# Half-sized steps spread over the heads: a new order of the attention and convolution stage of a streaming encoder block

## The chip, the cores and the metric

One Trainium2 chip, 8 cores. Each core runs the same program on its own batch element; nothing is exchanged between cores. The metric is the time of one execution in microseconds, taken from the slowest of the 8 cores.

## What is computed

One residual block of a streaming encoder for x of 4096 positions by 1024 channels per core. Cut to what matters here (the channel mixing follows it and is not touched):

```python
z = h @ w_in + b_in                      # h = RMSNorm(x) * (1 + scale) + shift
q, k, v, glu_a, glu_b, gate_a, gate_b = jnp.split(z, splits, axis=-1)
a = chunked_rel_attention(q, k, v, rel_bias) @ w_attn_o   # 8 heads of 64, 9 chunks of 64 keys
u = glu_a * jax.nn.sigmoid(glu_b)
u = causal_dwconv(u, w_dw, b_dw)         # depthwise over positions, width 31, 512 channels
u = jax.nn.silu(layer_norm(u, g_ln, b_ln))
cb = u @ w_conv_o + b_conv_o
y = jax.nn.sigmoid(gate_a) * a + jax.nn.sigmoid(gate_b) * cb
x = x + gate * rms_norm(y @ w_mix_o)     # then the gated MLP with a width-3 convolution
```

## The kernel before, in words

The kernel is raw engine code in three stages, each a block with one instruction stream per engine, and a barrier between the stages. The first stage (up to about 247 us) makes h and u. The third (from about 854 us) makes the gates, the merge, the output projection and the MLP. The change touches only the middle stage, from 247 to 854 us, and one wait at the start of the third.

**The middle stage.** The positions are cut into 8 slots of 512 and 32 blocks of 128. Attention runs as 256 "heads", one for each block and each of 8 attention heads, numbered 0 to 255. One head n is: `sc`, scores of 128 queries against up to 640 keys on TensorE (L766, L769), then on VectorE the bias and the row minimum (L935), on ScalarE the exponential (L820, 640 columns from head 32 on, 128 to 512 before); after each second head SyncE issues one DMA transpose of the probabilities (L638); and `pv`, the product with V (L785), for head n - 8. Every fourth head has an `at` step on VectorE that normalises four heads (L940, L944). Two PSUM regions hold scores (head n waits for VectorE to have read head n - 2), three SBUF buffers P hold the probabilities of two heads each, and four PT their transposes.

Between the heads lie the other steps:

- `qk` and `v`: 12 projections for each slot t (8 for q and k, 4 for v), 8 matmuls of 512 columns each (L730, L735). ScalarE evicts q and k (L797, L800), VectorE v (L847). Slot t must be ready at head 32t.
- `cv`: 32 convolution steps, numbered m = 0 to 31 in two passes of 16. Each is 32 matmuls of 64 columns (L746) and one eviction on VectorE into y32 (L855). Their band matrices are built two steps ahead by `wb`: a load of 256 KB (L665), four copies on ScalarE (L809), four subtractions on GpSimd (L682).
- Layer norm of each pass: `bn` (64 statistics on VectorE, L864), `lnm` (sums, and one small matmul L752), `lnv` (variance on VectorE, a power on GpSimd, L691), `ap` (64 normalisations, in pass 0 all on GpSimd, L696, in pass 1 all on VectorE, L896).
- `si`: 16 steps per pass: a transpose on VectorE (L908), tanh on ScalarE (L827) and an affine step on GpSimd (L703), and the product (`silu`, L837) on VectorE, which is issued at the next `si`. The tanh of step m waits for the product of step m - 1.
- Loads of the third stage's weights into SBUF that the convolution has left: the gate weights in one DMA (L710, 4 MB as written in bf16) when the last convolution matmul is done, and the three output weights (L714, 4 MB as written) after the last `si`. Both are issued by GpSimd.

**What sets the order.** `att_schedule()` writes one list of steps, and each engine walks this one list and executes its own part of each step, waiting on semaphores where it needs another engine's result. So a step's place in the list is its place on every engine. Before, the list has one convolution programme for each slot (table `conv`) and deals its steps and the 12 projections of the next slot between the 32 heads. A prologue ahead of head 0 has the 12 projections of slot 0, seven `cv` and nine `wb`. The steps `qk`, `v`, `cv` and `lnm` take two PSUM banks in turn.

## Time and profile before

| what | us |
|---|---|
| median of 3 runs (2356.55 to 2597.99) | 2358.81 |
| the profiled execution | 2355.07 |
| its span, first to last instruction (slowest core) | 2353.5 |
| spans of the 8 cores | 2340.0 to 2353.5 |
| TensorE busy, share of the span | 1916.6 (81%) |
| VectorE, ScalarE, GpSimd busy | 1419.4, 1048.0, 435.7 |
| middle stage: first matmul, head 0's scores, last exponential | 254.97, 306.61, 820.7 |
| last product of the middle stage; first matmul of the third | 848.1, 861.4 |

Busy time is time in which an engine executes. An idle stretch is put down to the engine or DMA that ended it, as in "<-POOL sb_yv L703": released by GpSimd's write of yv at line 703. PE is TensorE, PEld its weight loads, DVE VectorE, ACT ScalarE, POOL GpSimd, SP SyncE, whose DMA issues stand as SPq. Matmuls overlap: one of 512 columns lasts 379 ns and eight in a row 1.89 us, so sums go by the length of a row of many.

### The profile page before, as it was taken

The numbers are of one execution on the slowest core, as the hardware profiler recorded it, in microseconds if no ns is written. First come the engines' busy times: TensorE is split into PE (matmuls) and PEld (weight loads), VectorE is DVE, ScalarE is ACT, GpSimd is POOL, SyncE is SP. The second block draws the span as 40 slices with busy tenths as digits, with TensorE's granted clock in tenths as the row PEclk, the third lists the DMA queues.
The fourth block names the chain that finished last, engine by engine and source line by source line (L and its number), as shares of the span: only waits on it lengthen the run. The fifth ranks groups of instructions, "written<-read, shape, count | busy, mean of one in ns | idle before, by whom it ended". The sixth has DMA issues, their size and how long they took to land.

```text
span 2353.5 us, 34710 instructions; the slowest of 8 cores (2340.0 to 2353.5 us)
## 1 busy us (share of the span) xinstructions
PE 1916.6 (81%) x10356; PEld 867.8 (37%) x10548; DVE 1419.4 (60%) x2816; ACT 1048.0 (45%) x1892; POOL 435.7 (19%) x578
## 2 busy tenths in 40 slices
PE   0568478578857739999997988989898989899898
PEld 0223233224422214444443433434343434344343
DVE  1566038476757814454443686776768585858584
ACT  1355366367734613333332453544435353536252
POOL 0222682926602100111100000000000000000000
PEclk9989799879977569999998999999999999999999
DMA  9995237567774896899988761212121221212111
GB/s 216 204 285 133 65 88 141 106 136 150 157 142 93 161 205 158 162 177 165 174 130 233 231 192 41 72 46 68 41 77 49 72 54 54 72 48 65 50 37 54
DMA packets 368631, 282.70 MB, mean 120 GB/s; under 512 B 294848, under 2 KB 326976, under 8 KB 364992
## 3 DMA queue, kind: packets, MB, share of 16 engines
q1 hardware_dynamic: 300400, 224.37, 36.6%
q0 software_dynamic: 68048, 56.10, 16.3%
q8 instruction: 88, 1.44, 0.3%
q14 instruction: 95, 0.78, 0.1%
HBM read 209.12 MB, written 67.63 MB: 118 GB/s over the span
## 4 chain that ended last, share of the span: by engine, by line
PE 43%; DVE 7%; DMA 5%; issue 5%; ACT 2%; POOL 1%; SPq 1%; DVEq 0%; ACTq 0%; POOLq 0%
PE ps_all L1346 15%; PE ps_all L1365 13%; PE ps_all L1281 8%; PE ps_all L1312 3%; DMA x1s<-sb_xbuf 3%; PE ps_all L1296 2%; PE ps_all L1299 2%; DVE sb_acc L1551 2%; DVE sb_acc L1546 1%; DVE sb_gbuf L1452 1%; DMA sb_xbuf<-x 1%; DVE sb_GP L1551 1%; POOL sb_nst L1241 1%; ACT sb_crep L1409 1%; DMA sb_h2T<-sb_crep 1%
## 5 line engine op out<-in xcount | busy, mean ns | idle before, releaser
L820 ACT ACTIVATE sb_P<-sb_sc,sb_mn 128x640 bf16<-128x640 f32 (+4 forms) x256 | 200.0, 791 | 149.6 <-DVE sb_mn L935 124.1
L1281 PE MATMUL ps_all<-sb_hC,sb_R 128*128 128x512 bf16 x1002 | 235.7, 386 | 20.4 <-DMA sb_hC<-hTs 19.2
L1346 PE MATMUL ps_all<-sb_h2T,sb_R 128*128 128x512 bf16 x753 | 176.5, 391 | 37.9 <-DVE sb_acc L1551 26.6
L935 DVE CUSTOM_DVE_ANT_1 sb_sc<-ps_all,sb_nbias 128x640 f32<-128x640 f32 x196 | 157.8, 818 | 65.6 <-ACT sb_P L820 37.6
L1346 PE MATMUL ps_all<-sb_xbuf,sb_R 128*128 128x512 bf16 x753 | 173.4, 387 | 27.8 <-DVE sb_acc L1551 17.7
L1365 PE MATMUL ps_all<-sb_R,sb_gbuf 128*128 128x512 bf16 x799 | 188.0, 379 | 0.9
L1427 ACT ACTIVATE sb_acc<-ps_all,sb_colv 128x512 f32<-128x512 f32 x236 | 182.6, 774 | 0.0
L1546 DVE SCALAR_TENSOR_TENSOR sb_acc<-ps_all,sb_colv,sb_acc 128x511 f32<-128x511 f32 x236 | 167.8, 743 | 8.0 <-ACT sb_acc L1427 6.6
L1423 ACT ACTIVATE sb_tail<-ps_all 128x2 f32<-128x2 f32 x352 | 60.5, 172 | 236.1 <-PE ps_all L1346 224.9
L1551 DVE SCALAR_TENSOR_TENSOR sb_acc<-ps_all,sb_colv,sb_acc 128x510 f32<-128x510 f32 x236 | 164.7, 739 | 0.0
L730 PE MATMUL ps_all<-sb_hB,sb_wqkv 128*128 128x512 bf16 x475 | 133.8, 429 | 36.1 <-DMA sb_hB<-hTs 25.6
L1388 ACT ACTIVATE sb_gbuf<-ps_all,sb_dv 128x512 f32<-128x512 f32 x128 | 81.1, 684 | 174.1 <-PE ps_all L1281 174.1
L459 PE MATMUL ps_all<-sb_hT,sb_wglu 128*128 128x512 bf16 x501 | 119.3, 399 | 45.9 <-DVE sb_hT L507 45.3
L682 POOL TENSOR_TENSOR sb_R<-sb_stg,sb_R 32x512 bf16<-32x512 f32 x128 | 147.3, 1151 | 45.2 <-ACT sb_R L809 38.4
L1281 PEld LDWEIGHTS ps_all<-sb_hC,sb_R 128*128 128x128 bf16 x1024 | 101.2, 99 | 143.8 <-issue 28.1
L1439 ACT ACTIVATE sb_junk<-ps_all 128x1024 bf16<-128x1024 f32 x32 | 32.8, 1024 | 259.0 <-PE ps_all L1365 259.0
L766 PE MATMUL ps_all<-sb_KT,sb_QT 64*128 64x512 bf16 (+3 forms) x224 | 75.5, 337 | 86.1 <-DVE sb_mn L935 85.2
L785 PE MATMUL ps_all<-sb_V,sb_PT 128*128 128x65 bf16 x1200 | 88.3, 208 | 49.0 <-DMA sb_PT<-sb_P 49.0
L1566 DVE TENSOR_SCALAR sb_nst<-sb_nst 128x1 f32<-128x1 f32 x32 | 4.9, 154 | 201.5 <-ACT sb_junk L1439 201.5
L1346 PEld LDWEIGHTS ps_all<-sb_h2T,sb_R 128*128 128x128 bf16 x768 | 76.0, 100 | 136.5 <-issue 54.4
L1346 PEld LDWEIGHTS ps_all<-sb_xbuf,sb_R 128*128 128x128 bf16 x768 | 75.8, 99 | 123.4 <-issue 39.0
L1312 PE MATMUL ps_all<-sb_R,sb_yT 128*128 128x512 bf16 x504 | 115.1, 379 | 1.9 <-DVE sb_obuf L1491 1.5
(170 smaller groups left out, 3327.1 us busy)
## 6 DMA issues: line engine op xcount, KB each, us to landing
sb_rbuf<-x1s SPq DMA_DIRECT2D x64, 512.0 KB, 3.6
sb_xa<-x SPq DMA_DIRECT2D x32, 512.0 KB, 5.8
sb_xbuf<-x SPq DMA_DIRECT2D x32, 512.0 KB, 5.8
x1s<-sb_xbuf SPq DMA_DIRECT2D x32, 512.0 KB, 7.6
out<-sb_rbuf SPq DMA_DIRECT2D x32, 512.0 KB, 2.6
wupb<-w_up POOLq DMA_DIRECT2D x16, 704.0 KB, 12.4
sb_R<-w_ada SPq DMA_DIRECT2D x8, 1024.0 KB, 18.2
hTs<-sb_hT SPq DMA_DIRECT2D x8, 1024.0 KB, 7.6
```

Of the source, the lines that this page charges most:

```text
L459: mm = pe.matmul(bank(2 * (u % 3) + half), lhsT=wglu[:, dc, half * 512 + i * 128:half * 512 + (i + 1) * 128], rhs=hT[s % 3][:, dc, :], sta ...
L682: o = pool.tensor_tensor(out=W[m % 2][r, :, 2:4, 32 * g:32 * g + 32], in0=stg[m % 2][r, :, :].rearrange("p g (t n) -> p g t n", t=2), in1= ...
L730: mm = pe.matmul(pb, lhsT=wqkv[:, dc, b * 128:(b + 1) * 128], rhs=hB[a % 2][:, dc, :], start=(dc == 0), stop=(dc == 7))
L820: act.activation(out=P[m % NP][:, (b % 2) * w:(b % 2 + 1) * w], in_=sc[n % NSC][:, 0:n1 + n2], func=AF.Exp, scale=-1.0, bias=mn[:, b:b + 1 ...
L935: dve.tensor_tensor_reduce(out=dst, in0=src, in1=table, op0=ALU.add, op1=ALU.min, scale=1.0, scalar=first, accum_out=low).then_inc(*S_dve. ...
L1281: mm = pe.matmul(bank(2 * (n % 2) + half), lhsT=wg[:, dc, half * D + b * 128:half * D + (b + 1) * 128], rhs=hC[a % 2][:, dc, :], start=(dc ...
L1312: mm = pe.matmul(bank(6 + half), lhsT=yT[a % 2][:, dc, b * 128:(b + 1) * 128], rhs=wmo[:, dc, half * 512:(half + 1) * 512], start=(dc == 0 ...
L1346: mm = pe.matmul(bank(2 * (n % 2) + half), lhsT=wup[c][:, dc, half, :], rhs=h2T[mt % 2][:, dc, :], start=(dc == 0), stop=(dc == 7))
L1365: mm = pe.matmul(bank(4 + 2 * (c % 2) + half), lhsT=pr[(22 * mt + cc) % NPR][:, c * 128:(c + 1) * 128], rhs=wdn[cc][:, half * 512:(half + ...
L1427: act.activation(out=a[:, half, :], in_=bank(2 * (n % 2) + half), func=AF.Identity, scale=w2, bias=b).then_inc(*up_act.tick(n, half))
L1546: dve.scalar_tensor_tensor(out=a[:, half, 1:TS], in0=bank(2 * (n % 2) + half)[:, 0:TS - 1], scalar=w[half][1], in1=a[:, half, 1:TS], op0=A ...
L1551: dve.scalar_tensor_tensor(out=a[:, half, 2:TS], in0=bank(2 * (n % 2) + half)[:, 0:TS - 2], scalar=w[half][0], in1=a[:, half, 2:TS], op0=A ...
```

## The change

It replaces the list of the middle stage, and splits three kinds of steps:

- A projection becomes two steps of 4 matmuls (`qk` and `q2`, `v` and `v2`) that accumulate in the same bank, at least one head apart; a `cv` becomes two steps of 16 matmuls (`cv`, `c2`). The evictions on VectorE become steps of their own one head later (`ve`, `ce`).
- Each step between the heads gets a place by a number, in units of heads: projections every 2.5 heads, `cv` every 4.2 heads in pass 0 (heads 0.6 to 45) and every 3.9 in pass 1 (106.6 to 168), statistics in 16 groups of four at 47.5 and 170.5, normalisations in 16 groups of four, `si` 20 heads long from 87.7 and 210.7.
- The normalisations are shared: in each pass GpSimd does 32 and VectorE 32. An `si` transpose waits for both.
- The prologue begins with both `wb` and holds five `cv` in place of seven; it uses four banks in turn, the heads two.
- The `at` step of four heads stands one head later.
- The gate weights are loaded in eight DMAs, with places from head 172 to 221, and the output weights in four, with places 234 to 246. Only the first gate load and the first output load wait on anything of their own.

```diff
+    def step(m, g):
+        p, q = m // 16, m % 16
+        at.extend([(g, ("cv", p, q)), (g + 1, ("c2", p, q)), (g + 2, ("ce", p, q))])
+        if m + 2 < 32:
+            at.append((g + 1.5, ("wb", (m + 2) // 16, (m + 2) % 16)))
+    for m in range(5, 16):
+        step(m, 0.6 + 4.2 * (m - 5))
+    for m in range(16, 32):
+        step(m, 106.6 + 3.9 * (m - 16))
+    for p, g in ((0, 47.5), (1, 170.5)):
+        at += [(g + 1.5 * k, ("bn", p, k)) for k in range(16)]
+        at += [(g + 25, ("lnm", p, 0)), (g + 27, ("lnv", p, 0))]
+        for k in range(4):
+            at += [(g + 35 + 5 * k + i, ("ap", p, 4 * k + i)) for i in range(4)]
+            at += [(g + 40.2 + 5 * k + 1.2 * i, ("si", p, 4 * k + i)) for i in range(4)]
+    at += [(172 + 7 * i, ("ld", i, 0)) for i in range(8)] + [(234 + 4 * i, ("ld", 8 + i, 0)) for i in range(4)]
...
-                    elif k == "ap" and a == 0:
-                        for i in range(8 * b, 8 * b + 8):
+                    elif k == "ap" and b % 4 < 2:
+                        for i in range(4 * b, 4 * b + 4):
...
-                    if k == "bn" and a == 1 and b == 0:
-                        pool.wait_ge(*cv_pe.at(1, 15))
-                        pool.dma_start(out=wg, in_=win_v[:, :, 2560:4608]).then_inc(*l_wg.tick(0))
+                    elif k == "ld":
+                        if a == 0:
+                            pool.wait_ge(*cv_pe.at(1, 15))
+                        if a == 8:
+                            pool.wait_ge(*si_tr.at(31))
+                        if a < 8:
+                            pool.dma_start(out=wg[:, a, :], in_=win_v[:, a, 2560:4608]).then_inc(*l_wg.tick(a))
...
-                        for dc in range(8):
+                        for dc in range(0, 4) if k == "qk" else range(4, 8):
...
-                        if a:
-                            dve.wait_ge(*ap_dve.at(2 * (b // 4) + 1))
-                        else:
-                            dve.wait_ge(*ap_pool.at(0, 2 * (b // 4) + 1))
+                        dve.wait_ge(*ap_dve.at(a, 4 * (b // 4) + 3))
+                        dve.wait_ge(*ap_pool.at(a, 4 * (b // 4) + 1))
```

How the order changes, at three places. First TensorE among heads 8 to 15, whose scores have 256 columns. Before (128x512 is a projection, 128x64 a convolution step, 128x65 a product):

```order
L769 MATMUL ps_all<-sb_KT,sb_QT 128x256
L785 MATMUL ps_all<-sb_V,sb_PT 128x65
L769 MATMUL ps_all<-sb_KT,sb_QT 128x256
L785 MATMUL ps_all<-sb_V,sb_PT 128x65
L730 MATMUL ps_all<-sb_hB,sb_wqkv 128x512 x8
L769 MATMUL ps_all<-sb_KT,sb_QT 128x256
L785 MATMUL ps_all<-sb_V,sb_PT 128x65
L746 MATMUL ps_all<-sb_R 128x64 x32
L769 MATMUL ps_all<-sb_KT,sb_QT 128x256
L785 MATMUL ps_all<-sb_V,sb_PT 128x65
```

And now:

```order
L795 MATMUL ps_all<-sb_KT,sb_QT 128x256
L811 MATMUL ps_all<-sb_V,sb_PT 128x65
L771 MATMUL ps_all<-sb_R 128x64 x16
L795 MATMUL ps_all<-sb_KT,sb_QT 128x256
L811 MATMUL ps_all<-sb_V,sb_PT 128x65
L771 MATMUL ps_all<-sb_R 128x64 x16
L750 MATMUL ps_all<-sb_hB,sb_wqkv 128x512 x4
L795 MATMUL ps_all<-sb_KT,sb_QT 128x256
L811 MATMUL ps_all<-sb_V,sb_PT 128x65
L750 MATMUL ps_all<-sb_hB,sb_wqkv 128x512 x4
L795 MATMUL ps_all<-sb_KT,sb_QT 128x256
```

Each block of 8 or 32 matmuls has become two of 4 or 16 with scores and a product of another head between them.

Second, GpSimd in pass 0, from the power of the layer norm (sb_ln) over the normalisations (128x128) to the affine steps (sb_yv). Before:

```order
L691 TENSOR_TENSOR sb_ln<-sb_ln,sb_mhalf 128x64 [waits m_ln_dve]
L696 TENSOR_SCALAR sb_R<-sb_R,sb_ln 128x128 [waits m_lnv_pool]
L696 TENSOR_SCALAR sb_R<-sb_R,sb_ln 128x128 x7
L661 DMA sb_hB<-hTs 128x4096 [waits m_v_pe]
L696 TENSOR_SCALAR sb_R<-sb_R,sb_ln 128x128 x56
L703 TENSOR_SCALAR sb_yv<-sb_yv,sb_dv 128x512 [waits m_si_tr,m_si_act] x7
```

And now:

```order
L699 TENSOR_TENSOR sb_ln<-sb_ln,sb_mhalf 128x64 [waits m_ln_dve]
L704 TENSOR_SCALAR sb_R<-sb_R,sb_ln 128x128 [waits m_lnv_pool]
L704 TENSOR_SCALAR sb_R<-sb_R,sb_ln 128x128 x11
L712 TENSOR_SCALAR sb_yv<-sb_yv,sb_dv 128x512 [waits m_si_tr,m_si_act]
L704 TENSOR_SCALAR sb_R<-sb_R,sb_ln 128x128 x4
L712 TENSOR_SCALAR sb_yv<-sb_yv,sb_dv 128x512 [waits m_si_tr,m_si_act] x3
L704 TENSOR_SCALAR sb_R<-sb_R,sb_ln 128x128 x4
L712 TENSOR_SCALAR sb_yv<-sb_yv,sb_dv 128x512 [waits m_si_tr,m_si_act]
```

All 64 normalisations stood ahead of the first affine step; now 12 do, and the other 20 of GpSimd's 32 lie between affine steps.

Third, GpSimd from the last convolution matrix of pass 1 to the end of the stage. Before:

```order
L682 TENSOR_TENSOR sb_R<-sb_stg,sb_R 32x8x2x32 x3
L710 DMA sb_R<-w_in 128x8x2048 [waits m_wb_pool,m_cv_pe]
L691 TENSOR_TENSOR sb_ln<-sb_ln,sb_mhalf 128x64 [waits m_ln_dve]
L703 TENSOR_SCALAR sb_yv<-sb_yv,sb_dv 128x512 [waits m_lnv_pool,m_si_tr,m_si_act]
L703 TENSOR_SCALAR sb_yv<-sb_yv,sb_dv 128x512 [waits m_si_tr,m_si_act] x15
L714 DMA sb_R<-w_attn_o 128x4x1024 [waits m_si_tr]
L714 DMA sb_R<-w_conv_o 128x4x1024
L714 DMA sb_R<-w_mix_o 128x8x1024
```

And now:

```order
L725 DMA sb_R<-w_in 128x2048 [waits m_wb_pool,m_cv_pe]
L725 DMA sb_R<-w_in 128x2048 x3
L699 TENSOR_TENSOR sb_ln<-sb_ln,sb_mhalf 128x64 [waits m_ln_dve]
L725 DMA sb_R<-w_in 128x2048 [waits m_lnv_pool]
L704 TENSOR_SCALAR sb_R<-sb_R,sb_ln 128x128 x8
L725 DMA sb_R<-w_in 128x2048
L704 TENSOR_SCALAR sb_R<-sb_R,sb_ln 128x128 x4
L712 TENSOR_SCALAR sb_yv<-sb_yv,sb_dv 128x512 [waits m_si_tr,m_si_act]
L704 TENSOR_SCALAR sb_R<-sb_R,sb_ln 128x128 x4
...
L712 TENSOR_SCALAR sb_yv<-sb_yv,sb_dv 128x512 [waits m_si_tr,m_si_act] x7
L728 DMA sb_R<-w_attn_o 128x4x1024 [waits m_si_tr]
L728 DMA sb_R<-w_conv_o 128x4x1024
L732 DMA sb_R<-w_mix_o 128x4x1024 x2
```

Of the eight gate loads (sb_R<-w_in) four stand in a row behind one wait, one behind the power, and three between normalisations and affine steps. The four output loads stand in a row behind one wait. GpSimd executes nothing of the heads themselves.

## Rows read from the trace of the kernel before

**Rows 1.** All engines by stretch of the middle stage: stretch, length, then busy us, clock, DMA.

```profile
306.60:424.20 117.60, 93.22 (x779) 44.48 (x793) 78.67 (x282) 76.22 (x120) 65.32 (x57) 0.91 0.56 120
424.20:489.00 64.80, 32.48 (x234) 13.64 (x237) 25.64 (x65) 25.85 (x35) 54.90 (x70) 0.76 0.44 91
489.00:528.50 39.50, 32.58 (x198) 12.92 (x201) 33.46 (x78) 26.77 (x35) 8.25 (x11) 0.78 0.81 170
528.50:630.90 102.40, 86.75 (x996) 45.72 (x1009) 69.84 (x159) 83.32 (x123) 69.78 (x69) 0.95 0.75 148
630.90:708.00 77.10, 46.33 (x357) 20.69 (x360) 47.21 (x160) 30.55 (x41) 7.16 (x6) 0.82 0.79 149
708.00:753.30 45.30, 31.03 (x171) 11.70 (x170) 33.92 (x111) 19.24 (x26) 9.24 (x2) 0.70 0.42 83
753.30:784.70 31.40, 24.43 (x180) 10.38 (x182) 29.83 (x70) 23.36 (x31) 6.66 (x9) 0.83 0.71 154
784.70:820.70 36.00, 26.48 (x191) 11.40 (x191) 30.42 (x76) 25.07 (x32) 7.35 (x10) 0.50 0.90 161
820.70:849.20 28.50, 1.82 (x28) 1.38 (x25) 1.19 (x5) 0.83 (x1) 0.00 (x0) 0.50 1.07 182
```

The columns are PE, PEld, DVE, ACT and POOL busy (instructions), the clock granted to PE, the busy share of the 16 DMA engines, and GB/s.

**Rows 2.** The same stretches, exponentials (L820) alone: their count numbers the heads.

```profile
306.60:424.20 117.60, 43.66 (x64) 0.91 0.56 120
424.20:489.00 64.80, 18.41 (x23) 0.76 0.44 91
```

**Rows 3.** Order of time on all engines around 450 to 479 us: start, length, engine, line.

```profile
435.81 40.46 POOL L696 TENSOR_SCALAR sb_R<-sb_R,sb_ln 128x128 f32<-128x128 f32 x52
...
477.13 0.69 DVE L837 SCALAR_TENSOR_TENSOR sb_uT<-sb_th,sb_yv 128x512 bf16<-128x512 f32 x1 [29.25 <-POOL sb_yv L703]
...
478.71 0.37 PE L766 MATMUL ps_all<-sb_KT,sb_QT 64*128 64x256 bf16 x1 [29.80 <-DVE sb_mn L935]
```

**Rows 4.** Groups by form, 306 to 822 us: count, busy us, mean ns, idle before.

```profile
L696 POOL TENSOR_SCALAR sb_R<-sb_R,sb_ln 128x128 f32<-128x128 f32 x64 | 49.8, 786 | 0.2 <-POOL sb_ln L691 0.2
L691 POOL TENSOR_TENSOR sb_ln<-sb_ln,sb_mhalf 128x64 f32<-128x64 f32 x2 | 21.1, 10570 | 107.3 <-DVE sb_ln L890 107.3
L896 DVE TENSOR_SCALAR sb_R<-sb_R,sb_ln 128x128 f32<-128x128 f32 x64 | 17.1, 342 | 7.7 <-POOL sb_ln L691 7.7
L864 DVE BATCH_NORM_STATS2 sb_bnst<-sb_R 128x6 f32<-128x128 f32 x128 | 26.3, 279 | 0.0
L908 DVE STREAM_TRANSPOSE sb_yv<-sb_R 128x512 f32<-128x512 f32 x32 | 22.6, 706 | 0.0
```

**Rows 5.** The gate load: DMA issues from 637 to 666 us, then ScalarE in order of time.

```profile
sb_R<-w_in POOLq DMA_DIRECT2D x1, 4096.0 KB, 30.6
```

```profile
668.38 0.83 ACT L820 ACTIVATE sb_P<-sb_sc,sb_mn 128x640 bf16<-128x640 f32 x1 [21.41 <-DMA sb_PT<-sb_P]
```

**Rows 6.** The output loads: DMA issues from 815 to 852 us, then order of time.

```profile
sb_R<-w_mix_o POOLq DMA_DIRECT2D x1, 2048.0 KB, 28.4
```

```profile
818.68 0.91 POOL L714 DMA_DIRECT2D sb_R<-w_mix_o  x1
...
842.99 0.71 PE L785 MATMUL ps_all<-sb_V,sb_PT 128*128 128x65 bf16 x10 [21.89 <-DMA sb_PT<-sb_P]
```

**Rows 7.** The prologue in order of time: GpSimd's matrices, TensorE's last steps.

```profile
263.18 4.76 POOL L682 TENSOR_TENSOR sb_R<-sb_stg,sb_R 32x512 bf16<-32x512 f32 x4 [13.57 <-ACT sb_R L809]
...
269.13 4.77 POOL L682 TENSOR_TENSOR sb_R<-sb_stg,sb_R 32x512 bf16<-32x512 f32 x4
```

```profile
303.84 1.11 PE L746 MATMUL ps_all<-sb_R 128*128 128x64 bf16 x32 [1.39 <-POOL sb_R L682]
304.79 1.89 PE L735 MATMUL ps_all<-sb_wqkv,sb_hB 128*128 128x512 bf16 x8
306.61 0.23 PE L769 MATMUL ps_all<-sb_KT,sb_QT 64*128 64x128 bf16 x1
```

**Rows 8.** VectorE in order of time: the first and last of nine products, 505 to 533 us.

```profile
506.27 0.65 DVE L837 SCALAR_TENSOR_TENSOR sb_uT<-sb_th,sb_yv 128x512 bf16<-128x512 f32 x1
...
532.49 0.69 DVE L837 SCALAR_TENSOR_TENSOR sb_uT<-sb_th,sb_yv 128x512 bf16<-128x512 f32 x1 [2.02 <-POOL sb_yv L703]
```

More of the change, by code:

```diff
@@ new lines, in att_schedule @@
+    at += [(172 + 7 * i, ("ld", i, 0)) for i in range(8)] + [(234 + 4 * i, ("ld", 8 + i, 0)) for i in range(4)]
+    order = [("wb", 0, 0), ("wb", 0, 1)]
+    proj = [("qk", 0, c) for c in (4, 5, 6, 7, 0, 1, 2, 3)] + [("v", 0, i) for i in range(4)]
+    for n, u in enumerate(proj):
+        if u[0] == "qk":
+            order += [u, ("q2",) + u[1:]]
+        else:
+            order += [u, ("v2",) + u[1:], ("ve",) + u[1:]]
+        if n % 2 == 1 and n < 10:
+            m = n // 2
+            order += [("cv", 0, m), ("c2", 0, m), ("ce", 0, m), ("wb", 0, m + 2)]
@@ L94, in att_schedule @@
+    at.sort(key=lambda e: e[0])
     pend = []
[L96 removed]
+    for n in range(256):
         order.append(("sc", n // 8, n % 8))
[L98 to L124 removed]
@@ L125, in att_schedule @@
-    for n in pend:
-        product(n)
-    return order
-def n_fill(t, conv):
-    return len(conv[t]) + (12 if t < NS else 0)
+        if n >= LAG:
+            m = n - LAG
+            order.append(("pv", m // 8, m % 8))
+            if m % 4 == 0 and m:
+                order.append(("at", (m - 1) // 8, (m - 1) % 8 // 4))
+        while at and at[0][0] < n + 1:
+            order.append(at.pop(0)[1])
+    for m in range(256 - LAG, 256):
+        order.append(("pv", m // 8, m % 8))
+        if m % 4 == 0:
+            order.append(("at", (m - 1) // 8, (m - 1) % 8 // 4))
@@ L134, in gate_schedule, with bank_uses @@
+    assert not at
+    return order + [("at", NB - 1, 1)]
+def bank_uses():
+    table, last, n = {}, {}, 0
+    uses = [u for u in AS if u[0] in ("qk", "v", "cv", "lnm")]
+    first = AS.index(("sc", 0, 0))
+    for u in uses:
+        i = (0, 4, 1, 6)[n % 4] if AS.index(u) < first else n % 2
+        n += 1
+        table[u] = (i, last.get(i))
+        last[i] = u
+    return table
 def gate_schedule():
@@ L182 @@
 GS, AS, CS = glu_schedule(), att_schedule(), last_schedule()
-RING = {u: n for n, u in enumerate(u for u in AS if u[0] in ("qk", "v", "cv", "lnm"))}
-RINGS = list(RING)
+RING = bank_uses()
 XUSE = {u: n for n, u in enumerate(u for u in CS if u[0] in ("dn", "nrm"))}
@@ L698, in b_pool @@
                         o.then_inc(*ap_pool.tick(a, b))
+                        before = ap_pool.at(a, b)
                     elif k == "si":
```

142 lines of the change are left out of this document (57 added, 85 removed).

## The prediction

> **What bounds the kernel now.** The order of reading: the table of stretches, the order of time where an engine's busy column falls, the groups by form for unit costs, and the DMA issues. I number the heads by the exponentials: 64 in the first stretch, 23 in the second [rows 2], and so on; the nine stretches of [rows 1] are heads 0-63, 64-86, 87-106, 107-159, 160-191, 192-209, 210-229, 230-255, and the tail. The reader is to see that no engine bounds the whole of the middle stage. TensorE does in heads 107-159 (86.75 of 102.4 us, ScalarE close with 83.32) and nearly in heads 0-63 (93.22 of 117.6). VectorE does in 210-229 (29.83 of 31.4). In the others nothing is busy enough: 64-86 take 64.8 us with TensorE at 32.48, 160-191 take 77.1 us with TensorE at 46.33 and VectorE at 47.21, and in the tail of 28.5 us the engines do next to nothing while the DMA share is 1.07 [rows 1].
>
> Three holes explain most of that. (a) At 448 us VectorE waits 29.25 us for the affine step of the first `si`, because GpSimd has a row of 52 normalisations ahead of it that runs 40.46 us; TensorE loses 29.80 us [rows 3]. (b) The gate load is in flight for 30.6 us and the transposes of the probabilities hardly move beside it; the next exponential waits 21.41 us for a P buffer [rows 5]. (c) The three output loads, the last issued at 818.7 and landing 28.4 us later, hold back the last transposes, and TensorE waits 21.89 us [rows 6]. A smaller one: in pass 1 VectorE waits 7.7 us for the power on GpSimd [rows 4].
>
> **Prologue.** Its pace is GpSimd's: one matrix every 269.13 - 263.18 = 5.95 us [rows 7]. Head 0 follows the seventh `cv` (303.84) and a `v`, at 306.61. Now only the fifth counts, 11.9 us earlier, but two `v` (0.95 us to the next step, then 1.8 us each by the same rows) follow it: 288.0 + 4.0 with the old start, the old 303.84 being 291.94 for the fifth. GpSimd also waited 13.57 us for the first copies on ScalarE, which stood behind a first K eviction; with the matrices first in the list I take 3.5 us off. Head 0's scores then stand at about 293: gain 14. Bounds: 10 (no earlier start) and 17.
>
> **Heads 0-63.** They keep their projections and statistics nearly (48 of 64 groups' worth, so 16 x 0.205 = 3.3 us leave VectorE, by 26.3 us for 128 [rows 4]), and take two more `cv` (1.1 us of TensorE each [rows 7], 4.8 of GpSimd). TensorE's floor is 93.2 + 2.2 = 95. The half steps matter here: a step of 1.89 us or 1.11 us ahead of the next scores no longer lets VectorE and ScalarE run dry. I take 105: gain 13. Bounds: 0 (117.6 stays) and 22 (the floor).
>
> **Heads 64-86.** Hole (a) goes. The power (10.57 us) plus GpSimd's eight normalisations (6.3) end some 17 us after `lnv` at head 74, and the first `si` is at 87.7, 13.7 heads or about 21 us later; it costs nothing, and VectorE's first normalisation at head 84 is late enough too. Without the stall (64.8 - 29.8 = 35.0) 4 `si` leave (4 x 1.31 us, transposes 0.71 and product 0.65 less their overlap of 0.05) and 16 statistics (3.3), 8 VectorE normalisations (8 x 0.267 = 2.1, from 17.1 for 64) and the layer-norm sums (about 3.5 with TensorE's wait) come in. I take 37: gain 28. Bounds: 20 and 30.
>
> **Heads 87-106, and again 210-229: what is given back.** All 16 `si` of a pass now stand in 20 heads, with normalisations on both engines between them. Where `si` are dense today, nine products span 532.49 - 506.27 = 26.2 us, 3.28 us a step [rows 8]: the loop product, tanh, affine step, product crosses three engines and VectorE walks it in order. Now GpSimd has 4 normalisations (3.14 us) between affine steps six and more times a pass. The part of the loop that covers them is a product and a tanh, some 1.7 us, so each adds about 1.45 us, two in every four steps: 4.0 us a step at most, 3.6 on the mean of what I expect for the first twelve, 3.2 for the last four: 12 x 3.6 + 4 x 3.2 = 56 us. Today these stretches take 39.5 and 31.4 [rows 1]: they lose 16 and 25. Bounds for a stretch: 47 (VectorE's own work: 33.46 busy + 4 `si` at 1.31 + 24 normalisations at 0.267 = 45, plus little) and 68.
>
> **Heads 107-159.** 14 `cv` and 20 projections as before, in halves. Floor 86.75 [rows 1]; I take 93: gain 9, bounds 0 and 15. The pace of the matrices (5.95 us for 3.9 heads) isn't reached.
>
> **Heads 160-191.** GpSimd's list has four gate loads in a row behind one wait, and GpSimd follows no heads: places 172 to 193 hold back nothing. So 4/8 of the load come at once, 15.3 us. Today 30.6 us cost 21.4, so 9.2 are covered by the P buffers and the lag of eight heads [rows 5]; 15.3 cost about 6. The layer norm of pass 1 moves out of this stretch. 77.1 - 21.4 + 6, less some 5 us for the layer norm and a steadier list, is 57: gain 20; bounds 12 and 25. The fifth to eighth piece come singly or in pairs (up to 7.6 us), under the cover of 9.2.
>
> **Heads 192-209.** Today 45.3, with the 7.7 us wait [rows 4], 64 normalisations (17.1) and the first `si`. Now the twelve projections, three groups of statistics, the layer norm and 8 normalisations: TensorE 31.03 today, so 31: gain 14; bounds 8 and 17.
>
> **Heads 230 to the end.** The four output loads stand in a row behind the last `si` transpose, at head 229.3, not 234 to 246. They are 4 MB as before, 30.6 us by the gate load. Heads go on for six or so, wait until the loads have landed, and then 19 heads follow at 1.15 us (their transposes alone want DMA: share 0.90 over 36 us for 26 heads is 1.25 with the stores [rows 1]) and 4 us for the last products: 32 + 22 + 4 = 58. Today 36.0 + 28.5 = 64.5: gain 6. Bounds: -8 (transposes crawl, or the seven `si` saved here don't show) and +22 (transposes get through at once, hole (c) is closed).
>
> **Sum.** 14 + 13 + 28 - 16 + 9 + 20 + 14 - 25 + 6 = 63 us. The profiled execution took 2355.07, span 2353.5, so 2292; the median of the runs shown is 3.7 us above it, so 2296. The first and third stages have no changed work and keep their time.
>
> **A rule against it.** The unit cost of GpSimd's normalisation is 786 ns with VectorE mostly idle, VectorE's 342 ns with GpSimd idle [rows 4]; today they never run side by side. By the Trainium skill ("SBUF — State Buffer", the list under the two sides of SBUF) VectorE and GpSimd share a port pair as an exclusive lock, held for a whole instruction, when VectorE is in a two-port mode or has two SBUF inputs. By that rule the shared normalisations would block each other. It is the second rival below, priced from rows; no row shows it either way.
>
> **The rivals.**
>
> 1. *Dense steps at the upper bound.* Pitch 4.0 us and more in both passes: 64 to 68 us each, 16 to 24 more than I take, total about 2316. For it: the 5.9 us gap that one of today's steps has inside [rows 8]'s 26.2 us, and the gate loads that now land beside pass 1's stores. Against: VectorE's own work is only 45.
> 2. *The port.* A VectorE normalisation beside one of GpSimd waits half of 786 ns on average: 64 x 0.39 = 25 us at most, and the same for GpSimd: 2296 + 25 = 2321. Against: the products, with two SBUF inputs, took 0.65 to 0.69 us everywhere [rows 8].
> 3. *Better than I think.* The half steps bring the projections to their floors (9 + 6 more), dense steps go at VectorE's 47 (18 more), and the tail closes (16 more): about 2250.
> 4. *Slower.* One mechanism: the dense `si` loop, in 32 steps between heads 87-106 and 210-229. With everything else as above, it uses up the gain when a step takes 3.5 + 63/32 = 5.5 us, and at 6 us the time is 2296 + 32 x 2.5 = 2376. It would need a normalisation row in front of every affine step and a late store as well. The longest single gap today is about 5.9 us, so a step can cost that, but not every step.
> 5. *The loads do spread.* If I misread the list and the pieces keep their places, (b) and (c) vanish wholly: 6 + 22 - 6 = 22 better, about 2274. The order of GpSimd's list speaks against it.
>
> **Chances.** My forecast with its own range (2275 to 2311): 0.48. Rivals 1 and 2: 0.13 and 0.09, both mostly within 2%. Rival 3: 0.12; rival 5: 0.08; rival 4: 0.04; the rest, 0.06, is a mixture without a single cause near no change. The boundary is 2% of the median, 47 us, about what a measurement of this kernel can tell from no change: 2312 and 2406. Faster by over 2%: 0.48 + 0.12 + 0.08 + a little of 1 and 2 = 0.70. Slower by over 2%: 0.03. Within 2%: 0.27. The range for 8 in 10 takes in rivals 1, 2 and 5, and the better part of 3: 2258 to 2338.
>
> **What would show each step.** Head 0's scores near 293. No wait of VectorE over 5 us near head 88. Products of `si` 3.2 to 4 us apart in two clusters, with VectorE waiting for GpSimd's yv there more than today. Four gate loads issued within 4 us when the last `cv` ends, and a wait of ScalarE or TensorE for PT of 4 to 8 us. Four output loads issued right behind head 229, a wait for PT of some 20 to 25 us in the middle of the last 26 heads, and a tail after the last exponential of about 5 us in place of 28.5. The forecast is wrong if the dense steps run at VectorE's own work (better), if VectorE's normalisations last much more than 342 ns (worse), or if projections in halves leave heads 0-63 and 107-159 as long as they are.

## The result and the profile after

The changed kernel takes 2342.9 us (median of 5 runs), the one before 2358.81: 0.9936 of its time (95% interval 0.9919 to 0.9953), a gain of about 15 us where 63 were forecast. Some executions run in a slower state of the chip (here one of 2574.07 us), and ratios leave them out. In the profiled executions it is 2341.42 against 2355.07, and the whole gain lies in the middle stage: the third stage's first matmul starts at 848.1 in place of 861.4 us, 13.3 earlier.

The table of stretches, cut at the same heads as [rows 1]; the columns are the same.

```profile
296.50:415.70 119.20, 99.50 (x841) 44.55 (x855) 76.31 (x256) 78.97 (x125) 63.79 (x64) 0.86 0.63 131
415.70:454.80 39.10, 34.19 (x235) 13.07 (x237) 28.97 (x92) 23.63 (x32) 19.99 (x13) 0.91 0.69 123
454.80:511.20 56.40, 33.62 (x224) 13.61 (x228) 46.30 (x110) 31.13 (x41) 29.58 (x37) 0.76 0.60 129
511.20:626.70 115.50, 89.74 (x956) 44.11 (x971) 66.97 (x156) 83.44 (x122) 68.33 (x67) 0.93 0.69 127
626.70:687.30 60.60, 47.84 (x349) 19.03 (x354) 44.50 (x146) 30.78 (x42) 6.09 (x8) 0.84 0.83 157
687.30:718.60 31.30, 26.40 (x194) 10.47 (x195) 22.75 (x69) 18.63 (x26) 18.81 (x12) 0.97 0.83 126
718.60:777.20 58.60, 32.35 (x169) 11.46 (x172) 46.60 (x110) 29.45 (x38) 34.88 (x45) 0.57 0.75 138
777.20:828.70 51.50, 25.91 (x178) 10.69 (x178) 22.75 (x64) 20.23 (x26) 1.19 (x2) 0.50 1.04 170
828.70:848.20 19.50, 2.20 (x32) 1.91 (x33) 3.05 (x14) 0.70 (x1) 1.98 (x3) 0.50 0.56 149
```

Side by side, with heads 0-63 counted from head 0's scores (306.6 before, 295.3 after) and the last line up to the third stage's first matmul:

| stretch | before | forecast | after | miss |
|---|---|---|---|---|
| head 0's scores at | 306.6 | 293 | 295.3 | 2 |
| heads 0-63 | 117.6 | 105 | 120.4 | 15 |
| heads 64-86 | 64.8 | 37 | 39.1 | 2 |
| heads 87-106 | 39.5 | 56 | 56.4 | 0 |
| heads 107-159 | 102.4 | 93 | 115.5 | 22 |
| heads 160-191 | 77.1 | 57 | 60.6 | 4 |
| heads 192-209 | 45.3 | 31 | 31.3 | 0 |
| heads 210-229 | 31.4 | 56 | 58.6 | 3 |
| head 230 to the third stage | 76.7 | 70.6 | 70.9 | 0 |

The last forecast is the 58 us of the prediction and the 12.60 us that the third stage's first matmul waits for its input before the change.

38 of the 50 us that are missing lie in the two stretches where projections and convolutions stand between the heads. Both became longer, though the kernel does no more matmul work there than forecast. In heads 107-159 TensorE is busy 3.0 us more than before and the stretch is 13.1 us longer: mostly it waits. Waits of heads 107-159 (511 to 627 us): who waits, its line, for whom; us in total, times, longest.

```profile
DVE sb_sc L959 <- PE ps_all L795: 39.3, 26, 4.4
...
PE ps_all L757 <- DVE sb_V L873: 6.2, 4, 2.1
PE ps_all L750 <- ACT sb_QT L823: 6.1, 2, 3.8
...
PE ps_all L750 <- ACT sb_KT L826: 3.5, 3, 1.9
PE ps_all L750 <- DVE sb_R L881: 3.3, 3, 1.9
PE ps_all L757 <- DVE sb_R L881: 3.1, 2, 1.9
PE ps_all L771 <- ACT sb_QT L823: 2.6, 2, 1.6
```

And the kernel before, in its heads 107-159:

```profile
DVE sb_sc L935 <- PE ps_all L769: 11.6, 7, 3.0
PE ps_all L766 <- DVE sb_mn L935: 7.5, 7, 3.6
...
PE ps_all L730 <- ACT sb_QT L797: 3.3, 2, 1.8
...
PE ps_all L746 <- POOL sb_R L682: 2.6, 3, 1.2
...
PE ps_all L730 <- ACT sb_KT L800: 1.2, 1, 1.2
```

The step matmuls (L750, L757 projections, L771 convolution) wait for evictions of the steps before them: 26.4 us with the two small rows not shown (0.9 and 0.7), 4.5 before. 14.2 of these wait for VectorE's evictions (L873, L881), 12.2 for ScalarE's (L823, L826). Behind each stand the next scores, so VectorE's wait for scores has grown from 11.6 to 39.3. Two other waits of TensorE have nearly gone, that for VectorE's row minimum (7.5 before, 0.4 after) and that for the band matrices (2.6, none after), so that of 22 us of new waits some 10 show as idle time of TensorE. One such case in order of time:

```profile
562.39 0.64 PE L771 MATMUL ps_all<-sb_R 128*128 128x64 bf16 x16
...
564.48 0.82 DVE L959 CUSTOM_DVE_ANT_1 sb_sc<-ps_all,sb_nbias 128x640 f32<-128x640 f32 x1 [1.14 <-PE ps_all L795]
...
565.92 1.02 DVE L881 SCALAR_TENSOR_TENSOR sb_R<-ps_all,sb_bdwt 128x512 f32<-128x512 f32 x1
566.72 0.69 ACT L826 ACTIVATE sb_KT<-ps_all,sb_colv 128x512 bf16<-128x512 f32 x1
566.78 0.82 DVE L959 CUSTOM_DVE_ANT_1 sb_sc<-ps_all,sb_nbias 128x640 f32<-128x640 f32 x1
...
567.09 1.02 PE L750 MATMUL ps_all<-sb_hB,sb_wqkv 128*128 128x512 bf16 x4 [1.94 <-DVE sb_R L881]
```

The second half of a convolution step is through at 563.0. Its eviction starts at 565.9, since VectorE's list has another head and an `at` step ahead of it, and the first half of the step after next, which takes the same bank, waits for it until 567.1. VectorE idles 1.14 us in between, waiting for scores behind TensorE.

The other places, as forecast or not. The exponential waits once for the gate load's sake, and twice for the output loads' sake:

```profile
655.56 1.55 ACT L846 ACTIVATE sb_P<-sb_sc,sb_mn 128x640 bf16<-128x640 f32 x2 [5.89 <-DMA sb_PT<-sb_P]
802.28 1.55 ACT L846 ACTIVATE sb_P<-sb_sc,sb_mn 128x640 bf16<-128x640 f32 x2 [19.16 <-DMA sb_PT<-sb_P]
809.91 1.55 ACT L846 ACTIVATE sb_P<-sb_sc,sb_mn 128x640 bf16<-128x640 f32 x2 [6.08 <-DMA sb_PT<-sb_P]
```

The first four gate pieces stand in a row, as the order had it, and the normalisations have their new unit costs (groups by form, 296 to 830 us):

```profile
639.16 2.16 POOL L725 DMA_DIRECT2D sb_R<-w_in  x4 [8.37 <-PE ps_all L771]
```

```profile
L704 POOL TENSOR_SCALAR sb_R<-sb_R,sb_ln 128x128 f32<-128x128 f32 x64 | 53.1, 838 | 0.4 <-POOL sb_ln L699 0.2
L863 DVE SCALAR_TENSOR_TENSOR sb_uT<-sb_th,sb_yv 128x512 bf16<-128x512 f32 x32 | 22.5, 702 | 20.7 <-POOL sb_yv L712 14.9 <-DMA uts<-sb_uT 5.6
L922 DVE TENSOR_SCALAR sb_R<-sb_R,sb_ln 128x128 f32<-128x128 f32 x64 | 19.7, 377 | 0.0
```

### The profile page after: what moved, and what is told of

Its sections match the earlier page's. It is cut to its first block, busy times and chain, and to the rows that moved or that the text cites. A ratio compares the mean times of both kernels' runs of the same rounds, so it can differ in the third digit from the quotient of the medians.

```text
span 2339.9 us, 34778 instructions; the slowest of 8 cores (2323.2 to 2339.9 us)
## 1 busy us (share of the span) xinstructions
PE 1941.4 (83%) x10355; PEld 864.3 (37%) x10548; DVE 1424.1 (61%) x2816; ACT 1050.6 (45%) x1892; POOL 442.9 (19%) x586
## 4 chain that ended last, share of the span: by engine, by line
PE 42%; DVE 8%; issue 6%; DMA 5%; ACT 2%; POOL 1%; SPq 1%; DVEq 0%; ACTq 0%; POOLq 0%
PE ps_all L1370 14%; PE ps_all L1389 13%; PE ps_all L1305 8%; PE ps_all L1336 3%; DMA x1s<-sb_xbuf 3%; PE ps_all L1320 2%; PE ps_all L1323 2%; DVE sb_acc L1575 2%; DVE sb_acc L1570 1%; DVE sb_gbuf L1476 1%; DVE sb_GP L1575 1%; DMA sb_xbuf<-x 1%; POOL sb_nst L1265 1%; ACT sb_crep L1433 1%; DVE sb_GP L1570 1%
## 5 line engine op out<-in xcount | busy, mean ns | idle before, releaser
L959 DVE CUSTOM_DVE_ANT_1 sb_sc<-ps_all,sb_nbias 128x640 f32<-128x640 f32 x196 | 158.6, 817 | 102.0 <-PE ps_all L795 66.2
L750 PE MATMUL ps_all<-sb_hB,sb_wqkv 128*128 128x512 bf16 x475 | 145.2, 435 | 49.5 <-DMA sb_hB<-hTs 23.3
L469 PE MATMUL ps_all<-sb_hT,sb_wglu 128*128 128x512 bf16 x501 | 127.2, 418 | 42.8 <-DVE sb_hT L517 42.0
L1494 DVE SCALAR_TENSOR_TENSOR sb_gbuf<-sb_gbuf,ps_all 128x512 f32<-128x512 f32 x64 | 44.0, 687 | 120.7 <-PE ps_all L1323 108.4
```

What stands on the lines that cost most here:

```text
L469: mm = pe.matmul(bank(2 * (u % 3) + half), lhsT=wglu[:, dc, half * 512 + i * 128:half * 512 + (i + 1) * 128], rhs=hT[s % 3][:, dc, :], sta ...
L750: mm = pe.matmul(pb, lhsT=wqkv[:, dc, b * 128:(b + 1) * 128], rhs=hB[a % 2][:, dc, :], start=(dc == 0), stop=(dc == 7))
L959: dve.tensor_tensor_reduce(out=dst, in0=src, in1=table, op0=ALU.add, op1=ALU.min, scale=1.0, scalar=first, accum_out=low).then_inc(*S_dve. ...
```

## The experiments

The theory after the result: a step holds one of two PSUM banks from its first matmul to its eviction; halves one head apart and evictions two heads behind hold it longer, the step after next waits for the bank, and the heads' scores wait behind that step. One rival: the halving itself costs TensorE time (more switches of weights between heads). Another: it is the clock. A third: what was forecast for the loads and the dense `si` is off as well, and the table above hides it. Each ratio below is to the kernel before, timed again beside the experiment (medians 2353 to 2362 us); kernels of different experiments are compared by these ratios.

**e1_bank_by_kind.** Projections take one bank, convolutions and `lnm` the other.

```diff
-        i = (0, 4, 1, 6)[n % 4] if AS.index(u) < first else n % 2
+        i = (0, 4, 1, 6)[n % 4] if AS.index(u) < first else int(u[0] in ("qk", "v"))
```

> One edit to the changed kernel: among the heads the convolution steps and the layer-norm sums always take bank 0 and the projections always bank 1, in place of the two banks in turn. Theory A (the half steps hold a bank for two to three heads, and with two banks strictly in turn TensorE waits at the next first half for an eviction that stands late in VectorE's or ScalarE's list): TensorE's waits at the first halves (26 us in heads 107-159, some 11 in heads 0-63) fall to under 8 in all, VectorE's waits for scores fall with them, and the time is 2318 to 2325. Theory B (the halves cost TensorE itself, by filling and draining twice): no change, 2340 to 2346. Theory C (too many steps of ScalarE and VectorE stand between exponentials, banks are no matter): waits at first halves go, waits of VectorE for ScalarE grow by as much, 2338 to 2346.

Measured: 2390.51 us, ratio 1.0145 (1.0125 to 1.0165). Heads 107-159 take 125.7 us and heads 0-63 129.0. All three forecasts missed: theory A had the waits fall and the time go down to 2318 to 2325, and both rose.

```profile
DVE sb_sc L959 <- PE ps_all L795: 49.1, 25, 4.8
...
PE ps_all L750 <- ACT sb_QT L823: 14.7, 4, 5.4
PE ps_all L757 <- DVE sb_V L873: 10.7, 6, 2.4
...
PE ps_all L750 <- ACT sb_KT L826: 5.8, 4, 2.4
```

A projection now waits for the projection right before it, 2.5 heads earlier, and no longer for the step before the last. The waits for evictions in heads 107-159 are 31.9 us in place of 26.4, and 25.9 in place of 12.3 in heads 0-63. So the order in which steps take the banks matters, and less distance between the uses of a bank makes it worse. What a third bank among the heads would give was not tried.

**e2_whole_steps, e3_evict_early, e5_evict_late_whole.** Half steps and late evictions, taken apart. The places of a projection and of a convolution step, shortened:

```diff
 # the change
 at += [(g, u), (g + 1, q2 or v2)];  at.append((g + 2, ve));  at.extend([(g, cv), (g + 1, c2), (g + 2, ce)])
 # e2: whole steps, evictions at once
+at += [(g, u), (g, q2 or v2)];      at.append((g, ve));      at.extend([(g, cv), (g, c2), (g, ce)])
 # e3: half steps, evictions right behind the second half
+at += [(g, u), (g + 1, q2 or v2)];  at.append((g + 1, ve));  at.extend([(g, cv), (g + 1, c2), (g + 1, ce)])
 # e5: whole steps, evictions two heads behind
+at += [(g, u), (g, q2 or v2)];      at.append((g + 2, ve));  at.extend([(g, cv), (g, c2), (g + 2, ce)])
```

> One edit to the changed kernel: both halves of a projection or convolution step, and its eviction, stand at the first half's place again (whole steps, the new places otherwise). Theory A (bank held too long): a step holds its bank for less than a head, TensorE's bank waits fall as in the kernel before (some 5 us in heads 107-159), heads 107-159 take about 100 us as before and not 115, heads 0-63 some 108: 2318 to 2326. Theory B (a split costs TensorE about 0.1 us a projection and 0.2 us a convolution step): 10 us less at most, 2332 to 2336. If the halves help as I predicted blind, 2350 or more.

> One edit to the changed kernel: VectorE's evictions stand directly behind the second half, at the same head, and not one head later; halves and banks in turn stay. Theory A: TensorE's waits for VectorE's evictions at first halves (13 us in heads 107-159) shrink by more than half, those for ScalarE's evictions (12 us, untouched by the edit) stay: 2332 to 2338. Rival (the late place keeps VectorE from waiting for the second half, and that is worth more): 2345 to 2355.

> The changed kernel with both halves of each projection and convolution step at the first half's place, but VectorE's evictions left where the change puts them, two heads later. It parts the split of the matmuls from the time a bank is held. Theory A (held banks): the projections to q and k give their bank back at once, v and convolution steps hold it as long as in the changed kernel: TensorE's waits for VectorE's evictions in heads 107-159 stay at 12 us or more, those for ScalarE's go: 2330 to 2340. Theory B (the split itself): as fast as the whole steps with early evictions, 2317 to 2323.

Measured: e2 2320.19, e3 2330.20 and e5 2347.67 us. On the slowest core of each (times in us; waits of TensorE for evictions in heads 107-159, by the engine that evicts):

| kernel | ratio (95%) | heads 0-63 | heads 107-159 | waits for VectorE, ScalarE |
|---|---|---|---|---|
| before, whole, at once | 1 | 114.4 | 102.4 | 0, 4.5 |
| after, half, late | 0.9936 (0.9919 to 0.9953) | 119.2 | 115.5 | 14.2, 12.2 |
| e5, whole, late | 0.9943 (0.9920 to 0.9966) | 120.7 | 118.2 | 16.2, 3.5 |
| e3, half, early | 0.9885 (0.9865 to 0.9904) | 111.4 | 107.3 | 1.2, 16.6 |
| e2, whole, early | 0.9849 (0.9832 to 0.9866) | 106.8 | 101.8 | 0, 6.0 |

Heads 0-63 are counted here from the first exponential to the 65th in every kernel. The rows of heads 107-159, e2, e3 and e5 in turn, their limits rounded to 0.1 us:

```profile
497.70:599.50 101.80, 87.71 (x971) 45.34 (x971) 66.74 (x155) 82.52 (x120) 68.23 (x67) 0.93 0.77 143
```

```profile
501.00:608.40 107.40, 90.32 (x965) 43.58 (x965) 66.98 (x156) 83.57 (x122) 68.30 (x67) 0.92 0.65 136
```

```profile
511.40:629.60 118.20, 96.36 (x973) 46.89 (x971) 66.32 (x156) 83.13 (x120) 68.22 (x67) 0.87 0.65 125
```

and e5's largest waits for evictions there:

```profile
DVE sb_sc L959 <- PE ps_all L795: 41.0, 21, 5.2
...
PE ps_all L757 <- DVE sb_V L873: 6.8, 4, 2.1
...
PE ps_all L750 <- DVE sb_R L881: 4.8, 3, 1.9
```

The same on all 8 cores, since one core can be off by some us. Each core's heads are counted by its own exponentials; the numbers are medians in us, with the least and the most of the 8 for heads 107-159:

| stretch | before | after (half, late) | e5 (whole, late) | e3 (half, early) | e2 (whole, early) |
|---|---|---|---|---|---|
| heads 0-63 | 114.1 | 118.5 | 121.2 | 113.9 | 108.4 |
| heads 64-86 | | 38.7 | 42.2 | 39.6 | 42.5 |
| heads 107-159 | 102.5 (102.0 to 104.3) | 117.3 (115.5 to 119.8) | 114.4 (112.7 to 118.2) | 107.5 (106.4 to 109.8) | 100.1 (97.3 to 101.8) |
| heads 192-209 | | 29.3 | 33.3 | 29.8 | 33.1 |

The two causes separate. A late eviction on VectorE costs 14.3 us in heads 107-159 with whole steps (114.4 - 100.1) and 9.8 with halves (117.3 - 107.5); in heads 0-63 it costs 12.8 and 4.6. The waits for VectorE's evictions are there whenever the eviction is late (14.2 and 16.2) and nearly gone when it is not (1.2 and 0). Halves cost 7.4 us in heads 107-159 with early evictions and 2.9 with late ones, with waits for ScalarE's evictions of 16.6 against 6.0 and 12.2 against 3.5; in heads 0-63 they cost 5.5 with early evictions and give 2.8 back with late ones. Against whole steps with early evictions they bring no gain in either stretch.

They do bring one elsewhere. In heads 64-86 and 192-209, where projections but no convolution steps stand between the heads, both kernels with halves are 3 to 4 us shorter than both with whole steps, wherever the eviction stands. So the idea of the forecast, smaller steps ahead of the scores, holds there. Why it doesn't beside convolution steps wasn't tried.

As to the forecasts on record: e2 came out as theory A had it. In e3 the waits did, and the time is 2 us below its range. In e5 the waits did (16.2 stay, 3.5 are left), and the time is 8 us above its range: late evictions cost more than the theory had priced. Whether halving also costs TensorE time of its own stays open: on the rows above it is busy for 90.32 us in e3 and 87.71 in e2. That isn't what makes the late eviction dear, as e5 has no halves.

Most of the difference between the changed kernel and e2 is not the clock's. In heads 107-159 the three cores of the changed kernel with a granted clock of 0.93 take 115.5 to 115.8 us, and the four of e2 with 0.93 take 100.1 to 101.8; the changed kernel's other cores, at 0.89 to 0.91, take 116.7 to 119.8. In heads 0-63 its four cores with 0.93 or 0.94 take 117.0 to 119.1 us, and e2's three with the same take 108.4 to 109.3. So at the same clock some 15 of the 17 us between the medians remain, and nearly all of the 10.

**e8_one_gate_load.** The gate weights in one DMA where the first piece stands.

```diff
-                            pool.dma_start(out=wg[:, a, :], in_=win_v[:, a, 2560:4608]).then_inc(*l_wg.tick(a))
+                            if a == 0:
+                                pool.dma_start(out=wg, in_=win_v[:, :, 2560:4608]).then_inc(*l_wg.tick(0))
```

> The changed kernel with the gate weights in one DMA, issued where the first of the eight pieces stands. If the eight pieces are what closes the hole at the gate load (theory F), ScalarE waits about 21 us for a P buffer again as in the kernel before, heads 160-191 take 75 us in place of 60.6, heads 192-229 a little less: 2352 to 2358. Rival (four pieces go in a row anyway, the DMA work is the same, what is taken here is given back in heads 200-221): under 5 us, 2343 to 2348.

Measured: 2350.98 us, 0.9972 (0.9955 to 0.9989), 1 us below the range of theory F and above that of its rival. Heads 160-191 take 74.4 us in place of 60.6, and heads 192-229 give 5.3 back (28.1 + 56.5 for 31.3 + 58.6). The old wait is there again, beside 21.41 in [rows 5]:

```profile
673.84 1.55 ACT L847 ACTIVATE sb_P<-sb_sc,sb_mn 128x640 bf16<-128x640 f32 x2 [19.91 <-DMA sb_PT<-sb_P]
```

The eight pieces are worth about 8 us of the whole (0.0036 of 2359), less than the 14 in their own stretch.

**e4_quarter_loads.** Each output load follows the fourth `si` before it, in the same place.

```diff
-... + [(234 + 4 * i, ("ld", 8 + i, 0)) for i in range(4)]
+... + [(210.7 + 5 * i + 4.9, ("ld", 8 + i, 0)) for i in range(4)]
-                        if a == 8:
-                            pool.wait_ge(*si_tr.at(31))
+                        if a >= 8:
+                            pool.wait_ge(*si_tr.at(16 + 4 * (a - 8) + 3))
```

> One edit to the changed kernel: each of the four output loads is issued by GpSimd when its quarter of y32 has been transposed (heads 215 to 230), not all four behind the last transpose. Theory D (the four in a row block the transposes of the last 26 heads, which take 58 us with the tail): the hole of about 20 us near head 237 goes, heads 230 to the end take 34 to 40, heads 210-229 grow by 2 to 8 because the loads now run beside them: 2325 to 2333. Rival (the DMA work is the same and the stretch from head 210 on is bound by it): under 5 us, 2338 to 2343.

Measured: 2340.75 us, 0.9929 (0.9902 to 0.9956), not told apart from the change; the rival's range held, and theory D's did not. From head 230 on it is 18.7 us shorter (32.8 for 51.5) and in heads 210-229 18.8 longer (77.4 for 58.6):

```profile
DVE sb_uT L863 <- DMA uts<-sb_uT: 19.1, 7, 4.8
```

This wait was 2.8 us in the change. The loads now delay the stores of the dense `si` products. The gap is moved, not closed.

**e7_spread_si.** The `si` of pass 1 every 2.4 heads, over twice the heads, and all output loads behind the last.

```diff
+            w = 2.4 if p else 1.2
-            at += [(g + 35 + 5 * k + i, ("ap", p, 4 * k + i)) for i in range(4)]
+            at += [(g + 35 + (9.6 if p else 5) * k + i, ("ap", p, 4 * k + i)) for i in range(4)]
-            at += [(g + 40.2 + 5 * k + 1.2 * i, ("si", p, 4 * k + i)) for i in range(4)]
+            at += [(g + 40.2 + (9.6 if p else 5) * k + w * i, ("si", p, 4 * k + i)) for i in range(4)]
-... + [(234 + 4 * i, ("ld", 8 + i, 0)) for i in range(4)]
+... + [(246.8, ("ld", 8 + i, 0)) for i in range(4)]
```

> The changed kernel (halves kept) with the si steps of pass 1 every 2.4 heads (210.7 to 246.7) and the four output loads in a row behind the last of them, as in the kernel before. Theory E: heads 210-229 fall from 58.6 to about 36, 230-255 from 51.5 to about 40 or 50, since the loads now meet only the last nine heads, and the tail grows from 19.5 to 35: sum 115 to 120 against 130, 2327 to 2334. Rival (the 58.6 us are the normalisations of GpSimd beside VectorE's, a port they share): they stay in part, sum 124 or more, 2338 to 2343.

Measured: 2339.27 us, 0.9923 (0.9901 to 0.9946), outside the range of theory E (2327 to 2334).

```profile
718.70:758.40 39.70, 26.00 (x172) 10.00 (x172) 36.35 (x88) 23.44 (x31) 20.84 (x27) 0.69 0.94 170
758.40:821.40 63.00, 25.87 (x178) 10.72 (x178) 34.58 (x87) 25.50 (x33) 15.83 (x20) 0.50 0.95 162
```

Heads 210-229 take 39.7 us in place of 58.6: their length was the crowding of `si` (the normalisations of pass 1 move apart with them in this edit). But the rest has the other `si` and, later, the loads: 63.0 in place of 51.5, and the sum is 7.4 us better in this profile, which the times don't separate from nothing.

**e6_spread_and_quarters.** e2 and e7 together, with each output load behind its fourth `si` (`219.0 + 9.6 * i`).

> Three edits together, on the changed kernel: whole steps with evictions at once; in pass 1 the 16 steps si every 2.4 heads (210.7 to 246.7) and not every 1.25; each output load when its quarter of y32 is transposed. Theory E (the crowded si steps cost by their loop over three engines and by their stores, VectorE's own work being far less): heads 210-229 take about 38 us, 230-255 about 42, the tail 18, against 57, 54 and 18 with whole steps alone: 2285 to 2298. Rival (DMA-bound from head 210 on): 2308 to 2318.

Measured: 2313.75 us, 0.9800 (0.9775 to 0.9824), in the range of the rival, that the DMA engines bind from head 210 on, and not in that of theory E. Heads 210 to the last exponential take 98.8 us, 110.1 in the change.

```profile
701.60:750.40 48.80, 26.14 (x168) 10.66 (x170) 34.88 (x85) 23.08 (x29) 22.41 (x28) 0.64 1.02 160
750.40:800.40 50.00, 26.02 (x178) 10.82 (x178) 34.21 (x87) 25.61 (x34) 13.94 (x18) 0.50 1.08 183
```

Every engine is busy for less than three quarters of these stretches, and the DMA share is over 1. With `si` and loads both spread, this points to the DMA engines as the bound; the next run, with the later gate pieces out of heads 210-229, bears it out there.

**e9_early_gate_loads.** e6, with the gate pieces in pairs behind every fourth convolution step of pass 1, in heads 120 to 170.

```diff
-    at += [(172 + 7 * i, ("ld", i, 0)) for i in range(8)] + ...
+    at += [(106.6 + 3.9 * (4 * (i // 2) + 3) + 1.8 + 1.5 * (i % 2), ("ld", i, 0)) for i in range(8)] + ...
-                        if a == 0:
-                            pool.wait_ge(*cv_pe.at(1, 15))
+                        if a < 8:
+                            pool.wait_ge(*cv_pe.at(1, 4 * (a // 2) + 3))
```

> The kernel of three edits (whole steps, si of pass 1 every 2.4 heads, output loads by quarters) with a fourth: two gate pieces are issued each time the convolution has read a quarter of u32 for the last time (heads 120, 136, 151 and 167), and not four behind the last step and four later. Theory G (from head 192 on the DMA engines are the bound: share 1.02 and 1.07 there, against 0.77 in heads 107-159): heads 107-159 stay within 3 us of 100, heads 160-191 lose about 5, heads 192-255 lose 8 to 12: 2297 to 2305. Rival (the transposes in heads 107-159 are as sensitive as those after): what is won later is lost there, 2310 to 2318.

Measured: 2318.65 and 2327.54 us, too few times for a ratio, and both above the ranges of theory G and of its rival. The profile tells where the time goes:

```profile
503.60:633.70 130.10, 90.65 (x973) 45.56 (x974) 68.01 (x158) 82.47 (x121) 75.57 (x76) 0.85 0.96 138
695.00:727.00 32.00, 28.67 (x204) 11.92 (x202) 22.32 (x69) 19.61 (x27) 16.84 (x9) 0.92 0.67 118
727.00:765.50 38.50, 23.70 (x170) 9.81 (x167) 35.20 (x87) 23.15 (x30) 21.46 (x26) 0.73 0.85 155
```

```profile
ACT sb_P L847 <- DMA sb_PT<-sb_P: 27.0, 2, 17.3
```

Heads 210-229 gain 10 us against e6 (38.5 for 48.8), heads 107-159 lose 30 (130.1 for 99.9), 27.0 of them in two waits of the exponential for transposes. Over the 8 cores the median of heads 107-159 is 115.4 us, with 109.3 the least and 133.3 the most, where e6 has 99.4. So the loads cost this full stage more than they save later, by very different amounts from core to core.

**e10_pass0_wider** is e9, **e11_both_wider** e6, each with pass 0 looser too: statistics every 1.2 heads, its normalisations from head 77.5 on, its `si` every 1.5 heads from 82.7 on.

> The same with a fifth edit: in pass 0 the statistics stand every 1.2 heads, the layer norm six heads earlier, and the si steps every 1.5 heads from 82.7 on in place of 1.25 from 87.7. Theory E (crowded si steps cost by their loop over three engines): heads 64-106 together take 90 to 94 us in place of 99, 5 to 9 us less than the run before it. Rival (VectorE's own work of that stretch is the bound, wherever the steps stand): under 3 us.

> The kernel of three edits (whole steps, si of pass 1 every 2.4 heads, output loads by quarters; gate loads where the change has them) with pass 0 made wider as in the run before this one. What was seen there holds here: heads 64-106 take 92 in place of 99 us, heads 0-63 some 4 us more since 16 more statistics fall into them: 2308 to 2313, against 2314. Rival (in that run the gain of heads 64-106 was real and the loss in heads 0-63 was a chance of the core): 2304 to 2308.

Measured: e10 2324.06 us, 0.9834 (0.9816 to 0.9851); e11 2302.51 us, 0.9784 (0.9762 to 0.9806). Heads 64-106 take 92.0 us in e10 and 93.6 in e11, 99.0 in e6 (95.5 in the change), as theory E had it. The time of e11 lies below the range of its forecast (2308 to 2313) and of its rival; by its ratio it is 2308, on the border of the two. e11 and e6 overlap in their intervals; both are faster than the change and than the kernel before. e10 and e11 differ in the gate loads' place alone, and the early place is the slower.

## Why the prediction was wrong

- *Prologue*: 295.3 for 293. Matrices come every 5.95 us as read from [rows 7], and head 0 follows the fifth `cv` and two `v`. The first matrix starts at 261.24 for 263.18 us, 1.9 earlier where 3.5 was taken. The prediction's "288.0 + 4.0 with the old start" doesn't follow from its own terms: these give 291.94 - 3.5 + 0.95 + 2 x 1.8 = 293.0.
- *Heads 64-86 and hole (a)*: 39.1 for 37. The terms as listed add up to 38.7, and 37 was taken from them without a reason. The 29.25 us wait of [rows 3] is gone; VectorE waits for yv 2.1 us in all between 440 and 480 us.
- *Heads 87-106 and 210-229, the dense `si`*: 56.4 and 58.6 for 56 each. The pace of [rows 8], with GpSimd's normalisations added by [rows 4], held: the first twelve products of pass 0 come every 3.60 us and the last four every 3.05, for 3.6 and 3.2, and VectorE waits 6.5 us there for GpSimd's yv, 2.1 before. e7 shows that the crowded place is the cause.
- *Heads 160-191 and hole (b)*: 60.6 for 57, with a wait of 5.89 us where about 6 was taken. e8 brings the 20 us wait back.
- *Heads 192-209*: 31.3 for 31.
- *Head 230 to the end and hole (c)*: four loads in a row behind the last `si` transpose, a first wait of 19.16 us where 20 to 25 were named, and 70.9 for 70.6 in all. The miss of 0 is part luck: the last product ends 57.1 us after head 230 for 58, and the third stage's first matmul then waits 13.84 us for its input, 12.60 before.
- *Heads 107-159, where it failed*: "I take 93: gain 9". The term that failed is the gain of 9, with its bound of 0. The floor was TensorE's busy time in [rows 1], and the step assumed that halves bring the stretch nearer to it, with a gain of 0 as the worst. 115.5 was measured, 22 over the forecast and 13 over the kernel before. The bound "0" had no reason behind it: it took halves and separate evictions as something that can only help, and left out the resource that each holds longer, a bank out of two. Late evictions cost 10 to 14 us here and halves 3 to 7 (medians of the cores), and the 9 of gain were not there in any arrangement: on the slowest core 101.8 at best with the change's list, 99.9 with e6's.
- *Heads 0-63, the same step*: "The half steps matter here ... I take 105". With whole steps and evictions at once the stretch is 106.8 from the first exponential (about 108 from head 0's scores), close to the forecast of 105. But that forecast had its gain from the half steps, which with late evictions took it away: 120.4, outside the bound of 117.6. That whole steps come near 105 is luck, as the prediction names nothing else that would bring it there.
- *Rival 4, slower,* priced the dense `si` alone. The mechanism that did cost time was in no rival, so a mixture of seven sound terms and one wrong sign in two stretches fell outside the range. The prediction's last sentence did name the sign that came: projections in halves that leave heads 0-63 and 107-159 as long as they are.
- *Rival 2, the port.* GpSimd's normalisation rose from 786 to 838 ns and VectorE's from 342 to 377: 3.3 + 2.6 us more busy time over 64 each, and the products 702 ns. At most 7 us in all, not 25. The Trainium skill ("SBUF — State Buffer", the list under the two sides) has one engine block wholly while the other holds the shared pair; the trace shows that such blocks were rare here. Of VectorE's 64 normalisations 40 ran beside an instruction of GpSimd and lasted 401 ns on the mean, 743 at most, and the other 24 lasted 338. The argument that the prediction set against this rival had no weight: 31 of the 32 products before ran with GpSimd idle. In the changed kernel 12 ran beside it, with 752 ns on the mean for 672. The changed kernel's dense stretches came out at the forecast that left them out.
- *Rival 5, the loads spread*: it was rightly set aside, as the four gate loads in a row at 639.16 us show.
